# Delta rule stage: gate tiles moved among the levels, gate loads issued earlier, output norm summed on 32 rows

### What is the reference?

```python
h = rmsnorm(x, lp['norm1_g'])
z = h @ lp['w_in']                 # q/k/v, z_gate, and the branch gates gate_raw come from here
...
o, s_new = gdn_chunked(gq, gk, gv, beta, gdec, gdn_s0)     # 4 heads of 64, solved exactly
o = rmsnorm(o.astype(x.dtype), lp['gdn_out_g']) * jax.nn.silu(z_gate.reshape(n, t, GDN_HEADS, GDN_DV))
c_out = o.reshape(n, t, W_C)
...
proj = jnp.einsum('ntbw,bwd->ntbd', branches, lp['w_branch'])
gates = jax.nn.sigmoid(gate_raw.reshape(n, t, N_BRANCH, D_MODEL))
x = x + jnp.einsum('ntbd,ntbd->ntd', gates, proj) @ lp['w_out']
```

### What does the change do?

Tile r = 5 runs between the two zero levels, and each later tile one place earlier than before, so that r = 14 is in the last pass of the loop. The loads follow in that order; the load of the memory tokens goes before the loop, and both loads for the memory stage are issued right after it, ahead of the small stores. The sums of the output norm are formed on 32 rows for each half of the channels (64 rows of `rinv` in all); square root and reciprocal work on these, and four matmuls spread them over 128 rows again. The final product reads the spread roots from PSUM in four pieces.

```diff
@@ -1359,25 +1359,24 @@
         @ph.b.sync
         def _(sp):
             sp.dma_start(buf[:], A["sconv"][l]).then_inc(S("buf_loaded"), 16)
-            for r in range(2, 8):
+            for r in range(2, 9):
                 gate_load(sp, S, A, l, F, r % 2, FIRST + r, used=r - 1)
                 if r == 3:
                     sp.dma_start(st[:], A["sgdn"][l]).then_inc(S("state_loaded"), 16)
+            sp.dma_start(F["memT"][:], A["memT"]).then_inc(S("mem_loaded"), 16)
             with sp.Fori(0, 3) as k:
                 for i in range(2):
-                    gate_load(sp, S, A, l, F, i, FIRST + 8 + i + 2 * k, used=2 * k + (7 + i))
-            sp.dma_start(F["memT"][:], A["memT"]).then_inc(S("mem_loaded"), 16)
-            gate_load(sp, S, A, l, F, 0, FIRST + 14, used=13)
+                    gate_load(sp, S, A, l, F, 1 - i, FIRST + 9 + i + 2 * k, used=2 * k + (8 + i))
+            for i in range(2):
+                gate_load(sp, S, A, l, F, 1 - i, MLA_TILES + GDN_TILES + 1 - i, used=14 + i)
 
             sp.dma_start(A["o_conv"][l], raw[:, :, NP_TOK - 3:NP_TOK]).then_inc(S("stored"), 16)
             sp.dma_start(A["o_convs"][l, :, :, 2, :], raw[:, :, NP_TOK:T]).then_inc(S("stored"), 16)
             sp.wait_ge(S("buf_loaded"), 16)
             for i in range(2):
                 sp.dma_start(A["o_convs"][l, :, :, i, :], buf[:, :, i + 1, :]).then_inc(S("stored"), 16)
-            gate_load(sp, S, A, l, F, 1, MLA_TILES + GDN_TILES + 1, used=14)
             sp.wait_ge(S("state_s_ready"), 1)
             sp.dma_start(A["o_gdns"][l], st[:]).then_inc(S("stored"), 16)
-            gate_load(sp, S, A, l, F, 0, MLA_TILES + GDN_TILES, used=15)
             sp.wait_ge(S("state_ready"), 2)
             sp.dma_start(A["o_gdn"][l], ST[:]).then_inc(S("stored"), 16)
             sp.wait_ge(S("mem_loaded"), 16)
@@ -1467,20 +1466,21 @@
             pe.wait_ge(S("bB_done"), 1)
             turn(0)
             level_zero(0)
+            gate_multiply(pe, S, E, F, 1, 2, 3)
             pe.wait_ge(S("bB_done"), 2)
             turn(1)
             level_zero(1)
-            gate_multiply(pe, S, E, F, 1, 2, 7)
+            gate_multiply(pe, S, E, F, 0, 3, 7)
             pe.wait_ge(S("kv_ready"), 2)
             level(1)
-            gate_multiply(pe, S, E, F, 0, 3, 7, 6)
+            gate_multiply(pe, S, E, F, 1, 3, 7, 7)
             for i in range(6):
                 at = 32 * (i // 4)
                 mm = pe.matmul(bank[3][at:at + N, P * (i % 4):P * (i % 4) + P], y[:, i, NP_TOK:T], ident, start=True,
                                stop=True)
             mm.then_inc(S("sT_done"), 1)
             level(2)
-            gate_multiply(pe, S, E, F, 1, 3, 7, 7)
+            gate_multiply(pe, S, E, F, 0, 4, 7, 8)
             pe.wait_ge(S("gs_ready"), 4)
             for h in range(H):
                 mm = pe.matmul(bank[3][:, 0:GS], C("selg", H, P)[0:N, h, :], gs[:, h, :], start=h == 0,
@@ -1489,11 +1489,11 @@
             pe.wait_ge(S("rs_read"), 1)
             with pe.Fori(3, LAST) as k:
                 level(k)
-                gate_multiply(pe, S, E, F, 0, k + 1, 7, 2 * k + 2)
-                gate_multiply(pe, S, E, F, 1, k + 1, 3, 2 * k + 2)
+                gate_multiply(pe, S, E, F, 1, k + 1, 7, 2 * k + 3)
+                gate_multiply(pe, S, E, F, 0, k + 2, 3, 2 * k + 3)
             level(LAST, last=True)
 
-            pe.wait_ge(S("gate_copied"), 14)
+            pe.wait_ge(S("gate_copied"), 15)
             pe.wait_ge(S("oX_ready"), 1)
             for t in range(2):
                 mm = pe.matmul(bank[7][:, N * t:N * t + N], oX[:, 8 * t:8 * t + 8, :].rearrange("p a b -> p (a b)"),
@@ -1506,6 +1506,21 @@
                     mm = pe.matmul(bank[2][:, HD * h:HD * h + HD], XT[:, j, h, :], Rr[:, j, h, :], start=True,
                                    stop=True)
                 mm.then_inc(S("u_done"), 1)
+
+            def output_sums(i, at, to):
+                pe.wait_ge(S("osq_ready"), i + 1)
+                for t in range(2):
+                    mm = pe.matmul(bank[to][32 * t:32 * t + 32, 0:at.stop - at.start], C("blk")[:, 48:80],
+                                   osq[:, t, at], start=True, stop=True)
+                mm.then_inc(S("oss_done"), 1)
+
+            def spread_roots(i, at, to):
+                n = at.stop - at.start
+                pe.wait_ge(S("oinv_ready"), i + 1)
+                for t in range(2):
+                    mm = pe.matmul(bank[to[t]][:, 0:n], C("pick")[32 * t:32 * t + 32],
+                                   rinv[32 * t:32 * t + 32, at], start=True, stop=True)
+                mm.then_inc(S("ospread"), 1)
 
             def state(j):
                 for h in range(H):
@@ -1535,10 +1550,7 @@
                 o, a = HD * (h % 2), h // 2
                 pe.matmul(bank[3][o:o + HD, P * a:P * a + P], ST[o:o + HD, a, :], qg[o:o + HD, a, P:2 * P],
                           start=a == 0, stop=False)
-            pe.wait_ge(S("osq_ready"), 1)
-            for t in range(2):
-                mm = pe.matmul(bank[4][:, P * t:P * t + P], C("blk"), osq[:, t, FIRST_HALF], start=True, stop=True)
-            mm.then_inc(S("oss_done"), 1)
+            output_sums(0, FIRST_HALF, 4)
             values(1)
             pe.wait_ge(S("u_ready"), 2)
             for h in range(H):
@@ -1548,12 +1560,9 @@
             mm.then_inc(S("o_done"), 1)
             pe.wait_ge(S("us_ready"), 2)
             state(1)
-            pe.wait_ge(S("osq_ready"), 2)
-            n = T - P
-            for t in range(2):
-                mm = pe.matmul(bank[0][:, n * t:n * t + n], C("blk"), osq[:, t, REST], start=True, stop=True)
-            mm.then_inc(S("oss_done"), 1)
-            gate_multiply(pe, S, E, F, 0, 7, 1)
+            output_sums(1, REST, 0)
+            spread_roots(0, FIRST_HALF, (4, 5))
+            spread_roots(1, REST, (1, 7))
 
         @ph.b.scalar
         def _(act):
@@ -1600,22 +1609,22 @@
             for j in range(2):
                 act.wait_ge(S("kvT_done"), j + 1)
                 nc.scalar.copy(kv[:, j], bank[4 * j + 1][:]).then_inc(S("kv_ready"), 1)
-            gate_copy(nc, act, S, E, F, 5, 7)
+                if j == 0:
+                    gate_copy(nc, act, S, E, F, 5, 3)
+            gate_copy(nc, act, S, E, F, 6, 7)
             nc.scalar.activation(sc1[:, 1:2], eps, ACT.Sqrt)
             for k in (1, 2):
                 level(k)
-                gate_copy(nc, act, S, E, F, 5 + k, 7)
+                gate_copy(nc, act, S, E, F, 6 + k, 7)
             with act.Fori(3, LAST) as k:
                 level(k)
-                gate_copy(nc, act, S, E, F, 2 * k + 2, 7)
-                gate_copy(nc, act, S, E, F, 2 * k + 3, 3)
+                gate_copy(nc, act, S, E, F, 2 * k + 3, 7)
+                gate_copy(nc, act, S, E, F, 2 * k + 4, 3)
             level(LAST)
             for i, (at, src) in enumerate(((FIRST_HALF, bank[4]), (REST, bank[0]))):
-                n = at.stop - at.start
                 act.wait_ge(S("oss_done"), i + 1)
-                nc.scalar.activation(osq[:, :, at], src[:, 0:2 * n].rearrange("p (t n) -> p t n", t=2), ACT.Sqrt,
-                                     bias=eps, scale=1.0 / HD).then_inc(S("oroot_ready"), 1)
-            gate_copy(nc, act, S, E, F, 14, 1)
+                nc.scalar.activation(rinv[0:HD, at], src[0:HD, 0:at.stop - at.start], ACT.Sqrt, bias=eps[0:HD],
+                                     scale=1.0 / HD).then_inc(S("oroot_ready"), 1)
 
         @ph.b.vector
         def _(dve):
@@ -1829,19 +1838,24 @@
             dve.wait_ge(S("u_done"), 2)
             plain()
             decayed(1)
-            dve.wait_ge(S("oroot_ready"), 1)
-            step(v.reciprocal(osq[:, :, FIRST_HALF], osq[:, :, FIRST_HALF]), wait=False)
             dve.wait_ge(S("o_done"), 2)
             step(v.tensor_copy(oT[:, :, P:2 * P], bank[3][:, 0:256].rearrange("p (a t) -> p a t", a=2)))
             squares(REST)
+            dve.wait_ge(S("oroot_ready"), 1)
+            step(v.reciprocal(rinv[0:HD, FIRST_HALF], rinv[0:HD, FIRST_HALF]), "oinv_ready", wait=False)
             dve.wait_ge(S("osq_ready"), 2)
-            step(stt(oT[:], oT[:], V("gdn_g"), zg[:], ALU.mult, ALU.mult), wait=False)
+            step(stt(oT[:], oT[:], V("gdn_g"), zg[:], ALU.mult, ALU.mult), "o_scaled", wait=False)
+            dve.wait_ge(S("oroot_ready"), 2)
+            step(v.reciprocal(rinv[0:HD, REST], rinv[0:HD, REST]), "oinv_ready", wait=False)
             dve.wait_ge(S("ku_done"), 2)
             step(tt(ST[:].rearrange("p a e -> p (a e)"), SG[:].rearrange("p a e -> p (a e)"), bank[6][:, 0:P],
                     ALU.add), "state_ready", wait=False)
-            dve.wait_ge(S("oroot_ready"), 2)
-            step(v.reciprocal(osq[:, :, REST], osq[:, :, REST]))
-            step(tt(brT[:, 4:6, :], oT[:], osq[:], ALU.mult))
+            dve.wait_ge(S("o_scaled"), 1)
+            for i, (at, src) in enumerate(((FIRST_HALF, (4, 5)), (REST, (1, 7)))):
```

(4 more changed lines are left out.)

### Where does the old version spend its time?

One profiled execution on the slowest core, in us unless ns is written; L12 is line 12 of the kernel. 1 busy time (PEld: TensorE's weight loads), 2 busy tenths in 40 slices (PEclk: granted clock), 3 DMA queues, 4 the chain that ended last, 5 costly groups with the idle time before them and its releaser, 6 DMA issues. The chain is left out here.

```text
span 1508.4 us, 22910 instructions
## 1 busy us (share of the span) xinstructions
PE 1303.5 (86%) x8236; PEld 897.5 (60%) x8236; DVE 690.5 (46%) x1425; ACT 323.6 (21%) x626; POOL 182.9 (12%) x192
## 2 busy tenths in 40 slices
PE   5988988979789899977779889889798998998876
PEld 3967867866576544433249677778666765444432
DVE  4664775543553422222256657765345543222222
ACT  0212632100311212111111226321014022121111
POOL 0040000000000423321000500000000005133100
PEclk9998999989899789999999989999898997999998
DMA  5472021245238389999634610212543364999996
GB/s 203 127 250 70 0 73 57 86 98 226 71 136 328 135 342 408 409 409 409 274 125 168 223 56 1 86 43 97 130 182 124 136 275 168 370 408 409 409 409 243
DMA packets 89964, 308.06 MB, mean 204 GB/s; under 512 B 16368, under 2 KB 19200, under 8 KB 88192
## 3 DMA queue, kind: packets, MB, share of 16 engines
q1 hardware_dynamic: 86784, 296.18, 52.7%
q0 software_dynamic: 3072, 10.49, 2.0%
HBM read 403.30 MB, written 3.98 MB: 270 GB/s over the span
## 5 line engine op out<-in xcount | busy, mean ns | idle before, releaser
L503 PE MATMUL bank<-hT,wf 128*128 128x264 f32 x1024 | 253.5, 407 | 17.5 <-PEq L206 16.9
L503 PEld LDWEIGHTS bank<-hT,wf 128*128 128x128 f32 x1024 | 203.4, 202 | 60.7 <-issue 21.6
L2139 PE MATMUL bank<-tail_wbase,tail_scr 128*32 128x512 f32 x1024 | 186.9, 606 | 20.4 <-DMA tail_wbase<-in_w_gu 20.4
L2139 PE MATMUL bank<-tail_wover,tail_scr 128*32 128x512 f32 x512 | 185.9, 602 | 4.8 <-DMA tail_wbase<-in_w_gu 4.8
L2473 DVE TENSOR_TENSOR xT<-xT,bank 128x264 f32<-128x264 f32 x192 | 73.6, 425 | 147.4 <-PE bank L2168 145.0
L2155 PE MATMUL bank<-tail_wbase,tail_acT 128*32 128x512 f32 x512 | 95.2, 625 | 21.9 <-DMA tail_wbase<-in_w_d 14.5
L2115 PEld LDWEIGHTS bank<-tail_G,tail_hTM 88*128 88x128 f32 x528 | 70.0, 195 | 68.9 <-issue 64.7
L2155 PE MATMUL bank<-tail_wover,tail_acT 128*32 128x512 f32 x256 | 94.9, 615 | 7.6 <-ACT tail_acT L2317 3.8
L271 DVE TENSOR_TENSOR tail_Y<-bank,tail_Y 128x512 fp32r<-128x512 f32 x48 | 30.9, 686 | 145.8 <-ACT tail_Y L2322 145.8
L1988 POOL MEMSET tail_wover<- 128x3072 f32 x2 | 5.3, 2658 | 742.9 <-PE bank L2077 742.9
L2115 PE MATMUL bank<-tail_G,tail_hTM 88*128 88x256 f32 x528 | 87.3, 304 | 2.8 <-ACT tail_scr L2267 2.8
(11 more groups left out here) (529 smaller groups left out, 2088.8 us busy)
## 6 DMA issues: line engine op xcount, KB each, us to landing
tail_wbase<-in_w_gu SPq DMA_DIRECT2D x256, 512.0 KB, 15.0
tail_wbase<-in_w_d SPq DMA_DIRECT2D x128, 512.0 KB, 15.0
tail_wover<-in_w_gu ACTq DMA_DIRECT2D x128, 512.0 KB
wf<-in_w_gate SPq DMA_DIRECT2D x64, 512.0 KB, 3.6
tail_wover<-in_w_d ACTq DMA_DIRECT2D x64, 512.0 KB
proj_wfm<-in_w_fm SPq DMA_DIRECT2D x28, 512.0 KB, 3.5
wbr<-in_w_br SPq DMA_DIRECT2D x16, 512.0 KB, 3.5
tail_wo<-in_w_out SPq DMA_DIRECT2D x16, 512.0 KB, 6.2
```

What stands on the lines that cost most here:

```text
L503: mm = pe.matmul(E["bank"][to][:, 0:T], F["wf"][slot][:, k, :], E["hT"][:, k, :], start=k == 0, stop=k == KT - 1)
L2139: mm = pe.matmul(bank[0][W * p:W * p + W, :], HS[q // GROUP % 2][:, k, at + W * p:at + W * p + W], w[p][:, 512 * (k % 2):512 * (k % 2) + 5 ...
```

### How long did it take before?

| | before |
|---|---|
| median of 3 runs | 1518.26 us (1516.57 to 1524.91) |
| profiled execution, its own time | 1510.26 us |
| profiled execution, span | 1508.4 us |
| granted TensorE clock, mean | 0.945 |
| PE busy | 1303.5 us (86%) |
| PEld busy | 897.5 us (60%) |
| DVE busy | 690.5 us (46%) |
| ACT busy | 323.6 us (21%) |
| PE in the gate tiles (L503) | 253.5 us, x1024, mean 407 ns |

### What was expected?

The prediction took the delta-rule stage's end in each layer to be bound by the last gate tile, its follow-up load and the store behind it. 5.9 + 5.0 - 0.8 = 10.1 us gained gave 1508 us, between 1502 and 1514.

### What happened to the run time?

The kernel now needs 1.4% less time.

| | before | after |
|---|---|---|
| median, runs of the first comparison | 1521.59 us (4 runs) | 1499.90 us (4 runs, 1496.73 to 1503.79) |
| ratio, 95% interval | | 0.986 (0.9817 to 0.9904) |
| medians, a later comparison | 1518.85 us (10 runs) | 1498.11 us (4 runs), ratio 0.9876 (0.982 to 0.9931) |
| profiled execution, its own time | 1510.26 us | 1500.25 us |
| profiled execution, span | 1508.4 us | 1498.4 us |

The kernel became 1.4% faster (between 1.0% and 1.8%), where 1508 us, between 1502 and 1514, was forecast.

The account below looks back on a forecast made before the run.

Parts of the forecast that it names:

- That the end of the stage waited for the tile and what follows it: Delta-rule stage's end: norm over at 327.16, but the store, behind the tile's follow-up load, goes out only at 330.62.
- That nothing but the store's flight would remain: Delta-rule stage's end, after the change: only the store is left, waiting for the last state addition; the norm's products end within its flight.
- Its price: From the store's issue to the memory stage: 4.6 us, as read before the change.
- When the last state addition ends: VectorE's chain at the stage's end: addition over near 324.7 in the first layer, 1074.2 in the second; store issued there.
- The charge for the moved tile, 0.4 us a layer: Before the second zero level: a 3.73 us tile partly fills TensorE's 3.19 us idle time, transposes behind it; 0.4 us a layer.
- That the rest moves as a block: After the delta-rule stage's end: everything that follows is issued within its own stage and so shifts together.
- the strongest way to no gain: Memory stage's first two tiles lose about 2 us a layer and the inserted tile delays levels 3.7 us: about 1518 us.
- The other half of it: Levels of the delta-rule stage: the tile inserted early delays both chains of levels by its full 3.7 us.
- The sum: Both layers: 5.9 us and 5.0 us gained at the stage's ends, less 0.8 us for the moved tile, 10.1 us.
- The norm: VectorE at the stage's end: 1.74 us reciprocal no longer ahead of the second half's copy, two half-width ones before the addition.

### Why the prediction missed its size

The main cause of the measured fall from 1521.6 to 1499.9 us is that the change cuts a serial chain at the end of each layer's delta-rule stage: a gate tile of 16 matmuls at a lowered clock (6.1 and 5.1 us), then a 512 KB load for the memory stage that had to wait for the tile's weight buffer, then the store of the state queued behind that load, and only then the barrier. From the last subtraction of the triangular inverse to the memory stage it took 21.8 and 20.5 us before, and 14.0 us in both layers after, 14.3 us less in all. With the tile and the loads moved but the output norm left as it was, 12.3 of these 14.3 us were there. From that subtraction to the tail stage, the two layers together gave up 15.0 us. The medians stood 21.7 us apart; what lies beyond 15.0 us has no shown cause.

- **That the end of the stage waited for the tile and what follows it: right.** The prediction read the norm as finished 3.5 us before the store went out, and the load as the tile's consequence. With the matmuls alone put back at the end (norm as before the change, no load behind them), the stretches to the memory stage grew by 3.7 us over both layers; with the load alone put back there (new norm), by 4.6 us. With the norm as before, tile and load in a row cost 12.3 us. It is the order one behind the other that costs, and neither part alone explains it.
- **That nothing but the store's flight would remain: right. Its price: the step that failed.** The prediction added 4.6 us from the store's issue to the next stage, as read before the change. That flight had a 512 KB load ahead of it, which the change takes away: the store landed after 3.3 us before and 1.6 us after, and the next stage followed the store's issue by 3.4 us. That is 1.3 us a layer, 2.5 us in all; the store landed 1.7 us sooner after its issue, but SyncE then waited 0.4 us longer in the barrier. With the load alone put back ahead of the store, the next stage came 5.3 and 5.2 us after the store's issue. The Trainium skill, in "DMA: Bandwidth & Descriptors", section "Queues, rings and completion order", says that a transfer's semaphore increment lands only after every earlier write of that DMA engine, across its queues; by that rule a small store can't be done before a large load ahead of it, and the trace agrees (3.3 us behind the load, 1.6 us alone).
- **When the last state addition ends: too late.** It was predicted 11.1 and 10.9 us after the last subtraction (324.7 from 313.58, 1074.2 from 1063.34); 10.4 us was measured in both layers, against 10.1 us before the change. VectorE lost the old reciprocal of 1.74 us ahead of the second half's copy and did the two short ones in 0.94 and 0.99 us. This is another 1.2 us of gain that was missed, less 0.3 us as the store went out 0.2 us after the addition's end and not with it.
- **The charge for the moved tile, 0.4 us a layer: nearly right.** It was 0.1 to 0.2 us, as the tile filled an idle time of TensorE. A stretch at the lower clock, which costs 1.6 to 1.8 us and is there in most layers and not in others, is larger than this. With the old order of tiles it came ahead of the first level, with the new order in the pass of level 3.
- **That the rest moves as a block: right for the stages' order, wrong in its detail.** The memory stage begins with gate tiles. Its first tile was copied 6.5 us after the stage's start with the change, 5.5 and 6.7 us before it, and 3.7 us when extra matmuls ran up to the stage's end. So the loss of 2 us a layer to the lower clock that was named as the strongest way to no gain was 0.9 us in one layer and none in the other. The other half of it, that the inserted tile would delay the levels by its full 3.7 us, did not come.
- **The sum.** 10.1 us was predicted: 10.9 us at the two ends of the stage, less 0.8 us for the moved tile. At these ends 14.3 us were measured, and the terms above make up the difference (10.9 + 2.5 + 1.2 - 0.3). To the tail stage it is 15.0 us. Taken from the 1518.3 us that the forecast started from, 15.0 us would have ended at 1503.3 us, within the forecast's range; the median came out 3.4 us lower still. That part is in no step of the prediction. The medians of the kernel before lay between 1515.3 and 1521.6 us in the three comparisons. At an equal mean granted clock of 0.945 the kernels stand an estimated 14.5 us apart (1511.7 and 1497.2 us, lines through 17 and 8 executions); 3.7 us more go with a mean clock of 0.9416 before and 0.9451 after. Whether the change raises the mean clock stays open.
- **The norm.** It was treated as a small help to the addition. In fact it put the addition 0.3 us later (10.4 instead of 10.1 us after the last subtraction) and the norm's own end sooner. With the rest of the change in place, taking it back made the stage 1.0 us longer a layer, as the old norm's last product then ended the stage. Made alone, with the tile still at the end, it shortened the two stretches from the last subtraction to the memory stage by 6.2 us (those up to the tail stage by 7.0 us), since the tile then began 1.9 us sooner and ran at the full clock, in 3.83 us instead of 6.12 and 5.12. Neither was foreseen: the two parts of the change overlap, and the norm adds 2.0 us where the tile has gone.
- **The early issue of the loads** is worth nothing of its own at the stage's end. With the tiles moved and the loads issued among the small stores where they had been, the stretches were 14.0 us as well. That kernel's median was all the same 5.0 us above the change's in the same comparison, all seven runs above all four, and no trace shows why.

### What carries over to other kernels?

Look at the end of a stage for work whose only follower is a transfer of the next stage: it costs its own time and the transfer's, one behind the other, and moving it into an idle time of its engine frees both (6.8 and 5.5 us in the two layers here with the norm left as it was, for a charge of 0.1 to 0.2 us each). When a transfer is taken away, price the small ones that were queued behind it anew, and don't reuse their old flight time. "Issue the DMA early, do compute, wait on its semaphore late" is how the Trainium skill puts it in "DMA: Bandwidth & Descriptors", section "Rules for kernel authors"; here a load issued after the last state addition cost 2.4 and 2.2 us, and one issued 14 us ahead of it nothing, which the buffer allowed only once the tile had been moved.

### What did the runs show of the hardware?

Sixteen matmuls of 264 columns took 3.83 us or 6.12 us at the same place of the program. In the slow case TensorE had been idle for 1.96 us shortly before, and the clock over the tile was 0.60, that is mostly at the lower of its two levels (1.2 and 2.4 GHz); in the quick one the idle time was 0.75 us, and the clock stayed at 1.00. Both kernels did the same in the second layer (5.12 us at a clock of 0.72, and 3.83 us). The Trainium skill says of this clock, in "TensorE: Matmul & The Clock Gate", section "What's actually happening", that "the default state is throttled, and activity releases the throttle"; the trace agrees there, as the clock over the slow tile was 0.50 from 323.8 to 328 us and 1.00 from 329 us on, with the tile still running. It also showed the clock low in the midst of work. The stretches view of after, at level 3 in the first layer, has TensorE busy throughout at a clock of 0.50:

```profile
279.00:281.00 2.00, 2.00 (x12) 2.00 (x11) 0.48 (x1) 0.59 (x1) 0.00 (x0) 0.50 0.00 0
```

Such a stretch made that pass of the levels 14.2 us long instead of 12.6 us. It stood in this same pass in 9 of the 12 traced layers with the new order of tiles, and in no pass of the levels in the other three. Sixteen useless matmuls at the end of a stage (5.9 and 5.0 us) cost 3.7 us over both layers up to the next stage, and 1.7 us up to the stage after it, where layers of one run differ by 2 us on their own.
